# The second layer's feed-forward network: up for all channel tiles first, then down as seven block products

### Which function is being tuned?

```
def conv_ffn(h, w_up, conv_w, conv_b, w_down):
    gate, val = jnp.split(dwconv_centred(h @ w_up, conv_w, conv_b), 2, axis=-1)
    return (jax.nn.silu(gate) * val) @ w_down
x = x + gate_mod * conv_ffn(rmsnorm(x, w) * (1 + scale) + shift, ...)
```

### What was edited?

The last stage becomes `block_ffn`. It runs all 22 tiles of up first, with no down between. The products accumulate where they can in PSUM (a scratch bank holds product 1, then 1+3, then 1+3+5, and ACT copies each state out with `move`), so fewer DVE sums are left. ACT takes over the high part of three of the seven weight operands (`round_raw`). The activations of each pair of tiles are made into seven blocks of 128 x 512 (two kept by ACT in `even` and `odd`, four differences by DVE in `join`) and stored by SP to DRAM, 256 KB each.

Then down runs as seven block products over the 11 pairs: 2 x 2 blocks of output channels and pair members, by pair members and token halves. Each product has 11 steps; a step loads one activation block back (ring of three), ACT rounds a 128 x 512 weight piece and the block, POOL and DVE make the low parts, and PE runs 4 output blocks x 3 passes into four PSUM banks that collect all 11 steps; products that share an output go on in the same banks. The down weights are loaded as four quadrants of 128 x 5632 floats, and POOL makes their sums in products 2 to 5 (one a step in products 2, 3 and 5; in product 4 three ahead of the first step and one in each of the first eight). DVE adds results to `resid` after each product. `resid` itself is overwritten by the up operands, so the stage before stores it (`spill1`) as it is made, and it is loaded again at the hand-over.

```
@@ project, squares on ACT
                         act.activation(sq[:, s, span].unsqueeze(1), x[:, bass.ds(m, 1), span],
                                        ACT.Square).then_inc(squared, 1)
+                        if spill is not None:
+                            act.dma_start(spill[:, bass.ds(m, 1), :], x[:, bass.ds(m, 1), span]
+                                          ).then_inc(spilled, 16)
+                if spill is not None:
+                    act.wait_ge(spilled, 16 * tiles)
...
-def seven_ffn(c, block, layer, resid, wup_d, conv_d, wdn_d, out_d, holes):
...
+PAIRS = FT // 2
+RING = 3
+PRODUCTS = (0, 1, 2, 4, 3, 5, 6)
+DOWN = (1, 6, 0, 2, 3, 4, 5)
+TO = (("11",), ("21",), ("11",), ("21",), ("22",), ("12",), ("21", "22"))
...
+def block_ffn(c, block, layer, resid, first, seqs, wup_d, conv_d, wdn_d, blocks_d, spill_d, out_d):
@@ block_ffn, SP
+        def body(sp, f, s, pair):
+            if s:
+                store_value(f - 1, (s - 1) % 2, pair)
+            if s < LAST:
+                sp.wait_ge(sums, f * 4 + 4)
+                sp.dma_start(raw[:, 0, :, :], wup_d[f * 2 + 2]).then_inc(up_in[0], 16)
+            if s:
+                store_joined((s - 1) % 2, pair)
+            if s < LAST:
+                sp.wait_ge(w_split, f * 7 + 7)
+                sp.dma_start(raw[:, 1, :, :], wup_d[f * 2 + 3]).then_inc(up_in[1], 16)
+        units(sp, body)
...
+        up_done(0)
+        for k in range(RING):
+            load(0, k, k)
+        up_done(2)
+        load_weights("12", a12, 0, 1)
+        up_done(4)
+        load_weights("22", a22, 1, 1)
+        up_done(5)
+        load_weights("11", a11, 0, 0)
+        for k in range(KD):
+            up_done(5 if k < HK else 6)
+            sp.dma_start(resid[:, k, span], spill_d[:, k, :]).then_inc(resid_in[k], 16)
+        store_value(LAST, 1, PAIRS - 1)
+        store_joined(1, PAIRS - 1)
+        for k in range(RING, PAIRS):
+            if k == 6:
+                for q in range(7):
+                    sp.wait_ge(block_out[q], 16 * PAIRS + 16)
+                load_weights("21", a21, 1, 0)
+            sp.wait_ge(d_split, k - 2)
+            load(0, k, k % RING)
@@ block_ffn, POOL, up
+        def body(pool, f, s, pair):
+            pool.wait_ge(rounded, f * 3 + 1)
+            low_part(f, s, 0, u11)
+            pool.wait_ge(rounded, f * 3 + 2)
+            low_part(f, s, 1, u12)
+            pool.wait_ge(up_in[1], f * 16 + 16)
+            pool.nop(nofuse=True)
+            pool.tensor_tensor(s1[:, :, :], u21, u22, ALU.add).then_inc(sums, 1)
+            pool.wait_ge(sums, f * 4 + 1)
+            pool.tensor_tensor(s2[:, :, :], s1[:, :, :], u11, ALU.subtract).then_inc(sums, 1)
+            pool.wait_ge(sums, f * 4 + 2)
+            split(f, s, 2, 1, s2[:, :, :])
+            pool.wait_ge(w_split, f * 7 + 3)
+            pool.tensor_tensor(s2[:, :, :], u12, s2[:, :, :], ALU.subtract).then_inc(sums, 1)
+            pool.tensor_tensor(u21, u11, u21, ALU.subtract).then_inc(sums, 1)
+            pool.wait_ge(sums, f * 4 + 4)
+            split(f, s, 3, 2, s2[:, :, :])
+            split(f, s, 4, 3, s1[:, :, :])
+            split(f, s, 5, 4, u21)
+            pool.wait_ge(rounded, f * 3 + 3)
+            low_part(f, s, 6, u22)
@@ block_ffn, POOL, down
+        def step(pool, q, k, s, ring, turn):
+            w = (ring + 1) % RING
+            pool.wait_ge(dw_hi_set, s + 1)
+            pool.tensor_tensor(dw_lo[w][:, :], part(sources[q], k), dw_hi[w][:, :].bitcast(F32), ALU.subtract
+                               ).then_inc(dw_split, 1)
+            if q == 1:
+                pool.wait_ge(dw_split, s + 1)
+                pool.tensor_tensor(part(a22, k), part(a21, k), part(a22, k), ALU.add).then_inc(s1_set, 1)
+            if q == 2:
...
+            if q == 4:
@@ block_ffn, PE, down
+        for q in range(1, 7):
+            s = PAIRS * q
+            ready(s)
+            for m in range(HK):
+                pe.wait_ge(added, added_after(q - 1, m))
+                mm = run(q, 0, s, s % RING, (m,), True, False)
@@ block_ffn, ACT, up
+        def round_raw(f, s, pos):
+            half, part = (1, HK) if pos == 6 else (0, HK * pos)
+            act.wait_ge(up_in[half], f * 16 + 16)
+            act.wait_ge(product_done, f * 7 + (pos + 1))
+            act.activation(w_hi[(s + pos) % RING][:, :, :], raw[:, half, part:part + HK, :], ACT.Copy
+                           ).then_inc(rounded, 1)
...
+        def body(act, f, s, pair):
+            if s:
+                centre_value(f - 1)
+                move(f, ua, 0)
+                keep(f - 1, (s - 1) % 2, pair)
+                move(f, ub, 2)
+            round_raw(f, s, 6)
+            act.wait_ge(mixed, f * sums_n + 1)
+            move(f, ua, 4)
+            if s < LAST:
+                round_raw(f + 1, s + 1, 0)
+            act.wait_ge(mixed, f * sums_n + 2)
+            centre(f, 0)
+            if s < LAST:
+                round_raw(f + 1, s + 1, 1)
+            act.wait_ge(gate_read, f * ns + ns)
+            act.activation(y[:, 0, :], y[:, 0, :], ACT.Silu).then_inc(silu_set, 1)
@@ block_ffn, ACT, down
+        def step(act, q, k, s, ring, turn):
+            w = (ring + 1) % RING
+            act.wait_ge(product_done, s + (UPS + 1))
+            if ready[q] is not None:
+                act.wait_ge(ready[q], k + 1)
+            act.activation(dw_hi[w][:, :], sources[q][:, bass.ds(k * BANK, BANK)], ACT.Copy
+                           ).then_inc(dw_hi_set, 1)
+            act.wait_ge(d_in[ring], turn * 16 + 16)
+            act.activation(d_hi[ring][:, :], d_raw[ring][:, :], ACT.Copy).then_inc(d_hi_set, 1)
@@ block_ffn, DVE, up and down
+        def body(dve, f, s, pair):
+            if s:
+                first_value(f - 1)
+                taps(f - 1, 1)
+                product(f - 1)
+                first_gate(f)
+                join(f - 1, (s - 1) % 2, pair)
+            second_gate(f)
+            for part in range(len(value_parts) - 1):
+                second_value(f, part)
+            taps(f, 0)
+            second_value(f, len(value_parts) - 1)
...
+        def low_step(dve, q, k, s, ring, turn):
+            dve.wait_ge(d_hi_set, s + 1)
+            dve.tensor_tensor(d_lo[ring][:, :], d_raw[ring][:, :], d_hi[ring][:, :].bitcast(F32), ALU.subtract
+                              ).then_inc(d_split, 1)
...
+        dve.wait_ge(w_split, UPS)
+        for k in range(2):
+            low_step(dve, 0, k, k, k, 0)
+        first_value(LAST)
+        low_step(dve, 0, 2, 2, 2, 0)
+        taps(LAST, 1)
+        product(LAST)
+        join(LAST, 1, PAIRS - 1)
+        for k in range(RING, PAIRS):
+            low_step(dve, 0, k, k, k % RING, k // RING)
+        for q in range(1, 7):
+            down_steps(dve, q, low_step, 2, lambda: adds(q - 1))
+        adds(6)
```

More of the change, by code:

```diff
@@ new lines, in u, with slot @@
+    def u(half):
+        at = V0 if half else G0
+        return c.psf[:, at:at + n]
+    late = u(1)
+    tmp = c.psf[:, TMP:TMP + W]
+    place = (TMP, G0, TMP, G0 + W, TMP, V0 + W, V0)
+    home = [1024 * q + 192 if W == 640 else (4 + q) * BANK for q in range(HK)]
+    def slot(at):
+        return c.psf[:, at:at + W]
+    def units(eng, body):
+        body(eng, 0, 0, 0)
+        with eng.Fori(0, 3, 1) as i:
+            for s in range(6):
+                body(eng, i * 6 + (s + 1), s + 1, i * 3 + s // 2)
+        for f in (19, 20, 21):
+            body(eng, f, f, (f - 1) // 2)
@@ new lines, in down_steps @@
+    def down_steps(eng, q, body, head, between=None):
+        for k in range(head):
+            s = PAIRS * q + k
+            body(eng, q, k, s, s % RING, s // RING)
+        if between is not None:
+            between()
+        with eng.Fori(0, 3, 1) as i:
+            for j in range(head, head + 3):
+                s = PAIRS * q + j
+                body(eng, q, i * 3 + j, i * 3 + s, s % RING, i + s // RING)
+        for k in range(head + 9, PAIRS):
+            s = PAIRS * q + k
+            body(eng, q, k, s, s % RING, s // RING)
@@ L1514, in _, with parts, added_after @@
+    def parts(blk):
+        return ns if blk in ("11", "21") else 1
+    def added_after(q, m):
+        done = 0
+        for p in range(q + 1):
+            for blk in TO[p]:
+                done += parts(blk) * (HK if p < q else m + 1)
+        return done
     @block.sync
     def _(sp):
+        for q in range(7):
+            sp.sem_inc(block_out[q], 16)
         for h in range(2):
@@ new lines, in load_next, with save @@
+        def load_next(sp, q, k, s, ring, turn):
+            sp.wait_ge(d_split, s - 2)
+            load(q, k, ring)
+        def save(row, col, q, m):
+            at = first + W * col
+            sp.wait_ge(added, added_after(q, m))
+            sp.dma_start(out_d[:, row * HK + m, W * col:W * col + W], resid[:, row * HK + m, at:at + W]
+                         ).then_inc(stored, 16)
+        for q in range(1, 7):
+            down_steps(sp, q, load_next, 2)
```

(41 more changed lines are left out.)

682 lines of the change are left out of this document (391 added, 291 removed).

### Where does the old version spend its time?

One profiled execution on the slowest core, in us unless ns is written; L12 is line 12 of the kernel. 1 busy time (PEld: TensorE's weight loads), 2 busy tenths in 40 slices (PEclk: granted clock), 3 DMA queues, 4 the chain that ended last, 5 costly groups with the idle time before them and its releaser, 6 DMA issues. The chain is left out here.

```text
span 3455.1 us, 53810 instructions
## 1 busy us (share of the span) xinstructions
PE 3150.0 (91%) x19598; PEld 2589.7 (75%) x19598; DVE 2289.4 (66%) x3256; ACT 946.3 (27%) x1512; POOL 1200.4 (35%) x1007
## 2 busy tenths in 40 slices
PE   5999989887889999999998769999998799999998
PEld 3889966665778888888886537777777577877786
DVE  8986067886366666666666436666664677777777
ACT  3111245544121111111110335554542221111111
POOL 1322145551222222222220121222121376777764
PEclk8999999998999999999999869999999899999999
DMA  4558120004011111111100200000002111111111
GB/s 195 195 191 290 68 78 2 2 2 160 31 43 37 42 42 37 36 36 37 42 30 0 83 9 10 6 5 5 5 13 80 31 49 49 55 55 49 50 48 73
DMA packets 64395, 196.12 MB, mean 57 GB/s; under 512 B 7697, under 2 KB 21009, under 8 KB 62993
## 3 DMA queue, kind: packets, MB, share of 16 engines
q1 hardware_dynamic: 47280, 163.63, 14.5%
q10 hardware_dynamic: 16992, 30.83, 2.6%
HBM read 175.56 MB, written 18.87 MB: 56 GB/s over the span
## 5 line engine op out<-in xcount | busy, mean ns | idle before, releaser
L1431 DVE SCALAR_TENSOR_TENSOR resid<-ps,mod,resid 128x256 f32<-128x256 f32 x528 | 342.0, 661 | 259.5 <-PE ps L1327 259.3
L1334 PE MATMUL ps<-hf_hi,up_hi 128*128 128x512 f32 (+1 forms) x1056 | 376.6, 357 | 17.5 <-DVE hf_lo L295 12.8
L1334 PE MATMUL ps<-hf_lo,up_hi 128*128 128x512 f32 (+1 forms) x1056 | 376.6, 357 | 0.0
L1334 PE MATMUL ps<-hf_hi,up_lo 128*128 128x512 f32 (+1 forms) x1056 | 374.8, 355 | 0.0
L1792 DVE SCALAR_TENSOR_TENSOR resid<-ps,mod,resid 128x512 f32<-128x512 f32 x352 | 255.8, 749 | 96.1 <-PE ps L1600 95.6
L1621 PE MATMUL ps<-x_hi,w_spare 128*128 128x512 f32 x824 | 290.3, 395 | 9.9 <-DVE x_lo L1717 9.2
L1302 POOL TENSOR_SCALAR up_hi<-up_raw 128x1024 fp32r<-128x1024 f32 x44 | 46.3, 1053 | 690.0 <-PE ps L1334 655.8
L837 POOL TENSOR_TENSOR k_decayed<-decay,qk 128x256 f32<-128x256 f32 (+1 forms) x240 | 193.2, 833 | 193.3 <-ACT decay L1002 193.3
L131 DVE CUSTOM_DVE_ANT_0 ps<-adaw_ring,cond,adab 128x1024 f32<-128x1024 f32 x128 | 205.8, 1608 | 55.7 <-DMA adaw_ring<-in_adaw 44.9
L1334 PEld LDWEIGHTS ps<-hf_hi,up_hi 128*128 128x128 f32 x1056 | 201.5, 191 | 44.0 <-issue 19.2
L1334 PEld LDWEIGHTS ps<-hf_hi,up_lo 128*128 128x128 f32 x1056 | 200.8, 190 | 28.6
(11 more groups left out here) (320 smaller groups left out, 8582.1 us busy)
## 6 DMA issues: line engine op xcount, KB each, us to landing
up_raw<-in_up SPq DMA_DIRECT2D x88, 512.0 KB, 3.5
adaw_ring<-in_adaw SPq DMA_DIRECT2D x80, 512.0 KB, 4.1
dn_raw<-in_dn SPq DMA_DIRECT2D x44, 512.0 KB, 3.5
vr<-vr_out ACTq DMA_DIRECT2D x80, 128.0 KB, 3.1
adaw_first<-in_adaw SPq DMA_DIRECT2D x16, 512.0 KB, 22.5
wvr_raw<-in_wvr SPq DMA_DIRECT2D x8, 1024.0 KB, 7.2
x<-in_xT ACTq DMA_DIRECT2D x8, 640.0 KB, 17.0
r<-vr ACTq DMA_DIRECT2D x10, 512.0 KB, 3.8
```

Of the source, the lines that this page charges most:

```text
L1334: mm = pe.matmul(c.psf[:, at:at + w], a[:, half, k, :], b[:, k, t:t + w], start=(k == 0 and a is up_hi and b is h_hi), stop=(k == KD - 1 a ...
L1431: dve.scalar_tensor_tensor(resid[:, m, t:t + w], c.ps[:, 6 + j % 2, 0:w], c.mod[:, gate + m, cond[t]:cond[t] + 1], resid[:, m, t:t + w], A ...
```

### How fast was the old version?

| | |
|---|---|
| median of the runs, us | 3455.32 (3455.08 to 3456.81) |
| the profiled execution, span, us | 3455.1 |
| PE busy | 3150.0 us, 91%, 19598 matmuls |
| DVE, POOL, ACT busy | 2289.4, 1200.4, 946.3 us |
| granted TensorE clock, mean | 0.962 |
| DMA | 196.12 MB, mean 57 GB/s |

### What did the forecast say?

TensorE bounds the kernel before; with fewer matmuls, POOL's chain and the hand-over were to cost the gain. Sum: 2778.8 + 410 + 50 + 24.6 + 179.5 + 11 + 3 + 8 = 3465 us; own range 3456 to 3476, whole 3438 to 3486.

### Did it help?

The edit hardly moved the run time (+0.24%).

The changed kernel takes 3464.47 us, the median of ten runs (3462.55 to 3468.35); the kernel before, run beside it, 3456.92 (ten runs). The ratio is 1.0024, 95% interval 1.0014 to 1.0033: slower by a little more than a measurement can tell from nothing. The profiled execution took 3463.32 us, its span 3461.2, against 3455.1 before.

What follows compares the result with a forecast made beforehand.

Steps and rivals of the forecast that it cites:

- POOL's ordered chain: Up phase: nine POOL instructions in order, 11.0 us, make PE wait 1.4 us ahead of product 4 in each tile.
- start of tile 1: Second tile of the up phase, counted from 0: starts near 2778.8 us, bounds 2 us either way.
- tile 1 to tile 21: Up phase: 20 tiles at 20.5 us, 410 us; low end 19.04 a tile, high end 21.4.
- tile 21's start to step 3: Last up tile to the first down product's fourth step, its block load queued behind weights and residual: 50 us, bounds 42 and 61.
- steps 3 to 10: Last eight steps of the first down product: 8 x 2.72 plus 2.8 us lost to the lower clock, 24.6 us.
- six products, exclusion, boundaries: Down products 2 to 7: 179.5 us of matmuls, 11 for DVE and POOL excluding each other, 3 between products.
- tail: After the last matmul: DVE's remaining adds and the store, 8 us, bounds 7 and 9.
- First rival: Up phase: POOL's loop does not bind; 19.2 us a tile, 27 us less, 3438 us; chance 0.18.
- third rival: Hand-over at 325 GB/s and POOL's upper bound in the down phase: 3482 us; chance 0.15.
- the bound weighed in the prediction: Hand-over: the skill page's HBM limit of about 358 GB/s for one core; the sum would be 3471.5 us.
- six boundaries of 0.5: Down phase: PE's first step waits for DVE's adds between products, about 0.5 us each, 3.0 for six, bounds 0 and 7.
- second rival: Down phase: POOL and DVE do not meet, so 10.4 us less, 3454.6 us; chance 0.22.

### Why was the prediction right?

The causes were the ones forecast: POOL's ordered chain in the up phase, SP's queue at the hand-over, DVE and POOL excluding each other in the down phase. The sizes of the terms erred by up to 2.7 us, and errors cancel. By the trace of the profiled execution:

| term | predicted, us | measured, us | from |
|---|---|---|---|
| start of tile 1 | 2778.8 | 2776.1 | first matmul of its product 1, 2776.13 |
| tile 1 to tile 21 | 410 | 408.2 | tile 21 starts at 3184.34 |
| tile 21's start to step 3 | 50 | 52.0 | 3236.33 |
| steps 3 to 10 | 24.6 | 24.1 | last matmul 3260.17 and 0.23 |
| six products, exclusion, boundaries | 193.5 | 193.4 | last matmul 3453.53 and 0.23 |
| tail | 8 | 7.4 | end of the span |
| sum | 3465 | 3461.2 | |

So the span was put 3.8 us too long, and what lies around it too short: 0.2 us were left out, where the profiled execution shows 2.1 (3463.32 less 3461.2). The 0.2 came from one execution's span set against the median of several; where the record gives both for one execution of the kernel before, 1.7 to 1.85 us lie around the span. The two errors cancel to 1.7 us in the profiled execution and to 0.5 in the median of ten: that the forecast comes so close is luck in part.

**Start.** 2776.1 lies 0.7 us outside its bounds. From the start of the last Square to the stage's first matmul the change added 0.6 us (3.13 to 3.70), not 1.4: ACT issues the store 0.14 us after that Square's start, not behind it. From there to tile 1 the kernel lost 2.7 us, not 1.8; and the Square itself came 0.9 us earlier than in the profile of the kernel before.

**Up phase.** Predicted 20.5 us a tile; measured 20.26 in the steady part (20 periods are 405.1 us, from the wait at 2788.40 to that at 3193.53). That is 1.2 us over PE's 19.04, where 1.4 were forecast; the trace shows it as 0.92 of idle time, since it counts from a matmul's end. Tile 1 takes 3.1 us more, with two waits more (0.58 and 1.10) and a longer third (1.72), which the prediction did not have: so 408.2 is near 410 by two errors against each other. The runs with one sum moved show that the chain of POOL instructions is the cause. In the tile before the wait at 2910.01 its nine instructions take 10.99 us (11.0 summed). Where the 0.24 lies the same tile shows: from the last matmul of product 6 to POOL's low part are 1.14 us, not 1.4, mainly since ACT starts 0.04 us after that matmul's end and not 0.2. ACT's own path ends within 0.1 us of the slot's release, so which of the two holds the rounding stays open; POOL's chain follows either.

**First rival.** The run with the sum on DVE makes it true (PE at 19.2 us a tile) and shows that its price was wrong: 27 us less were forecast, the up phase ended 23.0 sooner, since the period was 20.26 and not 20.5, and an earlier end waits longer for the first quadrant (2.4). 3445.87 is what it gives, not 3438.

**Hand-over.** 4.67 and 16.49 us idle, where 4.5 and 17 were forecast, and SP's order as the cause: ACT waits for the fourth block load, which SP issues at 3221.98.

```profile
3221.98 4.47 SPq L1640 DMA_DIRECT2D d_raw<-blocks  x3
...
3234.92 0.63 ACT L2003 ACTIVATE d_hi<-d_raw 128x512 fp32r<-128x512 f32 x1 [16.48 <-DMA d_raw<-blocks]
```

That step 3 came at 52.0 and not at 50 lies in the queue: ACT has its block 50.6 us after tile 21's start, where the sum at 427 GB/s had 47.3; the transfers ran at 397 GB/s over 36 us, which is still fast enough to keep the third rival away. The Trainium skill ("Perfetto Trace Analysis", Roofline) allows a single core, where the other of its pair is idle, up to about 120% of its 358 GB/s; 397 is 111%, and the trace agrees with this page rather than with the bound weighed in the prediction.

The clock was mis-sized too. Its fall was taken once, for 2.8 us, but PE fell to 1.2 GHz after both idle times:

```profile
3209.50:3213.00 3.50, 3.50 (x9) 2.73 (x10) 3.31 (x4) 1.57 (x2) 2.48 (x2) 0.50 1.02 438
3237.00:3240.00 3.00, 3.00 (x9) 2.32 (x8) 2.76 (x2) 0.63 (x2) 2.22 (x2) 0.50 1.00 428
```

The three steps after the first idle time took 10.3 us where 8.2 were laid out (matmuls 0.43 us apart up to 3213.4, 0.23 after). That cost nothing: step 3 waits for its load either way, and the 2.1 us came out of the idle time. So 16.49 lies near 17 because a late load and slow steps offset each other.

**Down phase.** The sum of 14 us for exclusion (11) and six boundaries of 0.5 was right (13.9), its parts and places were not. The run with the low part from PSUM still takes 5.5 us over 179.5 (from its first product's last matmul at 3260.81 to the last of all at 3445.85), so exclusion, with the fall of the clock that it brings, costs 8.4 us and the rest 5.5, where 10.4 and 3.6 were taken. From product's start to product's start, less 11 x 2.72, products 2 to 6 lose 1.3, 6.2, 3.1, 0.9 and 1.0 us; the prediction had 1.0, 3.3, 6.1 and 0.4 for products 2 to 5, ahead of the boundaries. POOL's backlog of products 2 and 3 is not paid step by step: the ring hides it until product 4's first sums hold ACT, DVE and the adds, and PE pays 4.8 us there at once. Of product 4's 3.1, 2.0 are a third fall of the clock, behind that wait (its first ten matmuls take 4.3 us), which the prediction did not have. Exclusion costs POOL 0.46 us a step (0.5 estimated), and DVE as well, which the prediction left out: with the low part from PSUM PE's idle time at the other boundaries is 0.49 us, without 0.60 to 1.04. The second rival gave 3454.6 without exclusion; the run gave 3456.03.

### What carries over to other kernels?

When work that hides helpers is cut, lay the helpers' ordered chain against what is left: 30 us a tile of matmuls hid POOL, 19 did not, and one instruction given to an engine with time to spare brought 1.1 us a tile. At the seam between two phases, list what stands on the queue ahead of the first small load that is needed, and what a semaphore's waiter has queued behind it: reordering the same bytes was worth 15 us, and each wait taken away there showed the next one. A wait named for one engine is to be followed back until an engine is found that was not waiting itself.

### What did the runs show of the hardware?

- A DVE subtraction with two SBUF inputs and a POOL subtraction of the same size that meet in time lengthen each other: POOL 1.29 to 1.75 us, DVE 0.69 to as much as 1.82. One input of DVE's moved to PSUM takes both back.
- The clock fell (granted 0.50, 1.2 of 2.4 GHz) behind every idle time of PE from 2.71 us up in the down phase of the changed kernel and its nine variants, and stayed at 1.00 behind those of 1.40 us and less (window 3324 to 3326 us of the run with the low part from PSUM).
- The first part of a load cut in two still waits for what stands ahead of it: its 0.79 MB took 6.2 and 7.3 us to land, and the block loads ahead on the queue landed 4.4 and 3.7 us after its issue.
